# Low weights on GpSimd in four pieces, and indexed rows spread evenly over the down units

**Trace summary.** One profiled execution on the slowest core, in us unless ns is written; L12 is line 12 of the kernel. 1 busy time (PEld: TensorE's weight loads), 2 busy tenths in 40 slices (PEclk: granted clock), 3 DMA queues, 4 the chain that ended last, 5 costly groups with the idle time before them and its releaser, 6 DMA issues.

```text
span 2608.8 us, 33424 instructions
## 1 busy us (share of the span) xinstructions
PE 2384.8 (91%) x12399; PEld 1996.2 (77%) x12399; DVE 1949.1 (75%) x3495; ACT 991.1 (38%) x1670; POOL 825.5 (32%) x536
## 2 busy tenths in 40 slices
PE   7989999999999988888999998999777889899997
PEld 5768998999899978788999995688444667455555
DVE  7899898999999968788999886533577554155554
ACT  3332333333444422223333335321456433244442
POOL 4110467777500157676666641100000010000001
PEclk9999999999999989899999999999799999999999
DMA  6447467778777799999999971111000113100001
GB/s 246 178 157 254 149 203 229 253 243 254 226 270 265 255 393 351 362 337 359 341 334 329 330 254 46 57 65 57 9 1 1 33 41 101 47 19 19 10 1 65
DMA packets 162225, 465.93 MB, mean 179 GB/s; under 512 B 15504, under 2 KB 72976, under 8 KB 159632
## 3 DMA queue, kind: packets, MB, share of 16 engines
q1 hardware_dynamic: 100368, 304.40, 33.6%
q0 software_dynamic: 36864, 134.23, 14.1%
q10 hardware_dynamic: 24832, 25.17, 3.1%
HBM read 411.31 MB, written 52.43 MB: 178 GB/s over the span
## 4 chain that ended last, share of the span: by engine, by line
PE 53%; DVE 19%; issue 9%; POOL 8%; DMA 7%; ACT 4%; ACTq 0%; POOLq 0%; DVEq 0%
PE psum L427 5%; PE psum L429 5%; PE psum L428 5%; POOL arena L1910 4%; PE psum L435 4%; PE psum L436 4%; PE psum L437 4%; PE psum L544 3%; DMA arena<-in_v_rows,arena 3%; POOL arena L1931 2%; PE psum L856 2%; PE psum L453 2%; DVE weights_low L1368 2%; DVE arena L1581 2%; DVE small L1714 2%
## 5 line engine op out<-in xcount | busy, mean ns | idle before, releaser
L933 ACT ACTIVATE weights_high<-arena 128x1024 fp32r<-128x1024 f32 x355 | 374.6, 1055 | 448.3 <-PE psum L573 312.6
L1368 DVE TENSOR_TENSOR weights_low<-arena,weights_high 128x1024 fp32r<-128x1024 f32 x266 | 341.2, 1283 | 171.3 <-ACT weights_high L933 170.5
L571 PE MATMUL psum<-hidden_high,weights_high 128*128 128x384 f32 x1024 | 353.4, 345 | 54.0 <-DVE hidden_low L1620 47.5
L435 PE MATMUL psum<-x_high,weights_high 128*128 128x384 f32 x1024 | 352.1, 344 | 27.0 <-POOL weights_low L1916 19.6
L572 PE MATMUL psum<-hidden_low,weights_high 128*128 128x384 f32 x1024 | 348.9, 341 | 0.0
L573 PE MATMUL psum<-hidden_high,weights_low 128*128 128x384 f32 x1024 | 348.8, 341 | 0.0
L436 PE MATMUL psum<-x_low,weights_high 128*128 128x384 f32 x1024 | 343.7, 336 | 0.0
L437 PE MATMUL psum<-x_high,weights_low 128*128 128x384 f32 x1024 | 343.7, 336 | 0.0
L427 PE MATMUL psum<-x_high,weights_high 128*128 128x512 f32 (+1 forms) x696 | 276.8, 398 | 24.9 <-DVE weights_low L1368 19.9
L1916 POOL TENSOR_TENSOR weights_low<-arena,weights_high 128x1024 fp32r<-128x1024 f32 x89 | 229.2, 2576 | 202.0 <-ACT weights_high L933 201.4
L429 PE MATMUL psum<-x_high,weights_low 128*128 128x512 f32 (+1 forms) x696 | 271.6, 390 | 0.0
(11 more groups left out here) (236 smaller groups left out, 4293.6 us busy)
## 6 DMA issues: line engine op xcount, KB each, us to landing
arena<-in_stream SPq DMA_DIRECT2D x227, 512.0 KB, 3.9
arena<-in_v_rows SPq DMA_DIRECT2D x128, 512.0 KB, 6.1
arena<-in_ada_w SPq DMA_DIRECT2D x48, 512.0 KB, 3.4
hidden<-arena SPq DMA_DIRECT2D x128, 192.0 KB, 4.5
router<-arena SPq DMA_DIRECT2D x12, 2048.0 KB, 8.0
arena<-hidden SPq DMA_DIRECT2D x128, 192.0 KB, 7.0
arena<-router ACTq DMA_DIRECT2D x16, 1536.0 KB, 17.9
arena<-in_pair_w SPq DMA_DIRECT2D x8, 576.0 KB, 3.8
```

The costliest lines, as they stand in the source:

```text
L435: PE.matmul(bank[b][:, 0:N], wh[u % 2][:, k, :], xh[:, k, PICKED:T], start=k == 0, stop=False)
L571: PE.matmul(out, wh[w][:, n, :], hh[:, r, :], start=e == 0, stop=False)
L933: ACT.activation(wh[u % 2], slots[u % RING], AF.Copy).then_inc(*tick("weights_high", u))
L1368: DVE.tensor_tensor(wl[u % 2], slots[u % RING], wh[u % 2].bitcast(F32), ALU.subtract).then_inc(*tick("weights", u))
```

**Starting point.**

| what | before |
|---|---|
| three runs, us | 2628.07, 2610.98, 2617.15 |
| profiled execution, own time / span, us | 2610.14 / 2608.8 |
| mean granted TensorE clock | 0.974 |
| busy: TensorE, VectorE, ScalarE, GpSimd | 91%, 75%, 38%, 32% |
| GpSimd's low weights (L1916), first and last start | 271.0 to 686.8 us |
| down matmuls (L571 to L573), first and last start | 956 to 1564 us |

**Computes.**

```python
def peer_block(xb, w_q, sub_keys, expert_u, expert_v):
    q = (xb @ w_q).reshape(T, PEER_HEADS, 2, PEER_HALF)
    s = jnp.einsum('thpd,hpkd->thpk', q, sub_keys)
    sv, si = lax.top_k(s, PEER_TOPK)
    ...
    top_s, pos = lax.top_k(cand, PEER_TOPK)
    eidx = jnp.take_along_axis(cidx, pos, axis=-1)
    gate = jax.nn.softmax(top_s.astype(jnp.float32), axis=-1).astype(xb.dtype)
    u = jnp.take(expert_u, eidx, axis=0)
    act = jax.nn.gelu(jnp.einsum('thkd,td->thk', u, xb))
    v = jnp.take(expert_v, eidx, axis=0)
    return jnp.einsum('thk,thkd->td', gate * act, v)
```

**Patch.** The low weights that GpSimd makes beside the router come in four instructions of 128 x 256 instead of one of 128 x 1024; the semaphore is raised by the last. Of the 168 rows that remain for the down units, the first 124 units had each the ceiling of what was left over the units left: two in each of the first 44, one in each of the next 80. Now unit n has the difference of two floors, so that two-row and one-row units alternate over all 124.

```diff
-    used = 0
+    used = rest = 0
 ...
         else:
-            more = (len(ROWS) - used + LAST_ROWS - n - 1) // (LAST_ROWS - n) if n < LAST_ROWS else 0
+            rest = rest or len(ROWS) - used
+            more = (n + 1) * rest // LAST_ROWS - n * rest // LAST_ROWS if n < LAST_ROWS else 0
 ...
             POOL.wait_ge(*at("weights_high", u))
-            POOL.tensor_tensor(wl[u % 2], slots[u % RING], wh[u % 2].bitcast(F32), ALU.subtract).then_inc(
-                *tick("weights_pool", u))
+
+            for k in range(0, KC, 2):
+                part = slice(k, k + 2)
+                last = POOL.tensor_tensor(wl[u % 2][:, part, :], slots[u % RING][:, part, :],
+                                          wh[u % 2].bitcast(F32)[:, part, :], ALU.subtract)
+            last.then_inc(*tick("weights_pool", u))
```

**Outcome.** Run time went up by 0.97%.

The changed kernel takes 2643.44 us (median of four runs, 2639.75 to 2643.94) beside 2615.24 us for the kernel before (median of four, 2610.98 to 2628.07): a ratio of 1.0097, 95% interval 1.006 to 1.0133. It is 28 us slower. The profiled execution took 2639.75 us, with a span of 2638.4 us and a mean granted clock of 0.976.

The account below looks back on a forecast made before the run. In the down units TensorE should mostly stay fed, with transfers the next limit at 4.54 us; 4.45 us a unit was taken. Winning 34 us there and charging 6 us beside the router gave 2589 us, range 2563 to 2616.

Parts of the forecast that it names:

- 34 us won in the down units: Down projection: 124 units at 4.45 us, 552 us, against 586 us for 44 two-row and 80 one-row units.
- I charge 6 us: Stage beside the router: total loss forecast for cutting GpSimd's low-weights instruction into four pieces, 6 us.
- 0.3 to 0.9 us a unit: Beside the router: estimated start-up the four pieces add to GpSimd's 2.58 us, up to 0.2 to 0.3 us each.
- the chain has little slack: Beside the router: the chain matmul, ScalarE, GpSimd, matmul has little slack; TensorE already waits 19.6 us there.
- VectorE's waits behind one long GpSimd instruction may shrink, but TensorE does not wait for VectorE there: Beside the router: four pieces may shorten VectorE's waits, on which TensorE does not wait; no size given.
- The prediction's own bound from the transfers: Down units: 1.64 MB a mixed unit at 351 GB/s over 0.97 takes 4.54 us, the next limit.
- just inside: Down units: VectorE's mix of two-row and one-row units takes 4.21 us, under TensorE's 4.27 us.
- The sentence on the other side: Whole kernel: 89 units stall 0.6 us, 53 us; transfers leave 23 us won; about 2647 us; chance of slower 0.08.

**Why the prediction was wrong.**

The prediction forecast 2589 us, with 34 us won in the down units and 6 us lost beside the router. The kernel took 2643.44 us, 28 us more than before.

**The main cause is the four pieces on GpSimd.** They made a unit's low weights, which TensorE waits for, take 3.45 us instead of 2.58 on average, and TensorE paid 45 us for that over 89 units. With the pieces alone the kernel took 2656.22 us, a ratio of 1.0151 (1.0126 to 1.0176); with the even rows alone it took 2592.6 us, 0.9903 (0.9876 to 0.993). In the changed kernel the stage beside the router grew from 415.8 to 460.9 us, while the down units shrank from 607.9 to 588.7 us.

**The step that failed: "I charge 6 us" for the pieces.** It is the term that was mis-sized, 6 us forecast and 45 us measured. The prediction's own 0.3 to 0.9 us a unit make 27 to 80 us over 89 units; it wrote that the chain has little slack, and charged 6 us without saying what would take up the rest. Two things went into the 45 us.

- The length of a group. The prediction had 0.3 to 0.9 us more a unit, for starts alone. Measured: 0.87 us, from 2.58 to 3.45. The shortest group of four is 0.43 us longer than the shortest single instruction, so three more starts cost about 0.14 us each. The other 0.44 us are GpSimd standing still while VectorE works: the mean of a group lies 0.66 us above its shortest, where it lay 0.22 us above for one instruction; with VectorE's row products cut to an eighth of their columns it fell to 0.27 us above.
- What a longer group costs. The chain from matmul over ScalarE's high part and GpSimd's low part back to the matmul already ended in 19.6 us of waiting. With 0.87 us more a unit the wait is 52.6 us, 33 us more. After five of its 51 waits, each with TensorE idle for 1.8 to 2.3 us, the granted clock fell to 0.50 (1.2 GHz), for 17 us in all, with matmuls of 0.52 us instead of 0.33; in the kernel before it was 1.00 through the whole stage. Counted by TensorE's own time, the stage has 34.6 us more of idling (20.6 to 55.2) and 10.5 us more of being busy (395.2 to 405.7) for nearly the same matmuls: together the 45 us. The clock was in the prediction for the down units, not here.

**"VectorE's waits behind one long GpSimd instruction may shrink, but TensorE does not wait for VectorE there" was right for direct waits, and its other half was missed.** One instruction of 2.4 us made VectorE wait (a cast of 128 columns took 2.42 us beside it). Four pieces let VectorE in between: its row product fell from 1.68 to 1.32 us, and GpSimd waited in its place (pieces of 0.73 us took 1.83 and 1.77 us beside a row product). VectorE had nothing to win, since it then stood 94 us waiting for rows to land; GpSimd was on the path. It got a little back: its row fetches, which run on it between the low weights, waited 11.1 us for VectorE in the kernel before, and no longer did. The test: with VectorE's row products cut to an eighth of their columns beside the router, the four-piece stage fell from 460.9 to 439.2 us and the mean group from 3.45 to 3.05 us, while the same cut with one instruction, run on another chip, gave only 9.7 us (415.8 to 406.1). So about 12 us of the 45 (10 to 17 with the spread of that stage between profiles) belong to those row products running between the pieces. How the remaining 33 us divide between the three starts and VectorE's other instructions stays open; in the length of a group the starts are the larger part, 0.43 of the 0.60 us that are left. The Trainium skill, "SBUF — State Buffer", section on SBUF's two separate sides, states that GpSimd and a VectorE instruction with two SBUF inputs or in a two-port mode take a shared pair of ports by an exclusive lock for a whole instruction; the trace agrees, with the cast of 2.42 us on one side and the pieces of 1.83 and 1.77 us on the other.

**The down units: right in mechanism, half in size.** The forecast was that the early two-row units wait for VectorE and that the mix would just fit under TensorE's 4.27 us; the number taken was 4.45 us a unit, 34 us won. The early stretch did gain, from 415 to 528 matmuls per 100 us, and the clock rose to 1.00, but the late stretch, 563 before, fell to 520: 4.6 us a unit, 19 us won. The prediction's own bound from the transfers was 4.54 us, and they are busy 96 to 98% of the time; it went 0.09 us under that bound, a third of the way to TensorE's 4.27, for no reason that a row gave. With the bound itself its sum would have had 23 us won. With the even rows alone and half of each unit's weight bytes left out (all partitions, half the columns) the stage fell from 591.1 to 573.9 us. So the transfers do hold it back. VectorE, which had been computed as "just inside", was then busy 93 to 98%; that it is the next bound is read from this share and was not tried.

**The sentence on the other side came close.** It had a stall of 0.6 us in each of the 89 units and a down unit held at 4.54 us by the transfers, 2647 us. Measured: 45/89 = 0.5 us, 4.6 us, 2643 us. Part of that is luck: it had all of the 0.9 us of extra length as starts, and half of the 0.87 us measured was standing still for VectorE. The range stated, up to 2616 us, ended 27 us below the time: it had no room for a stall in every unit, though a row already showed TensorE waiting there.

**What to carry to other kernels.**

Before an instruction is cut into pieces so that another engine gets in between, ask which of the two engines the path waits for: a share of waiting that moves from an engine with slack to one without is a loss, even though the one with slack gets visibly faster. A step that already ends some waits of TensorE, as the low weights do here, has little room, so part of its extra length is paid again in each unit (here 0.5 of 0.87 us in each of 89), and the lower clock after some of the longer waits is part of the price. Spreading an uneven load wins only down to the next bound, which has to be worked out for the evened rate; here the transfers were busy 96 to 98% at it.

**What the runs showed of the hardware that was not expected.**

A load of 256 KB into partitions 0 to 63 landed no sooner than 512 KB into all 128 (8.1 and 7.1 us), and the queues stayed full at 275 to 300 GB/s instead of 348 to 358; the same 256 KB as half the columns of all partitions landed after 5.5 us and brought the queues down to 0.88 to 0.90. A group of four GpSimd instructions of 0.735 us (median) each took as much as 5.46 us, with pieces of 2.35 and 1.77 us beside VectorE's row products. The single instruction of 2.40 us (median) took at most 3.60 us in the kernel before, and 4.83 us at the longest with the even rows alone.
